# The softmax normalisation of 16 attention units moved from a pass over the rows into the turn by the identity

### Which function is being tuned?

```python
sc = jnp.einsum('bshd,bmhd->bhsm', qh, kh).astype(jnp.float32) * MEM_HEAD_DIM ** -0.5
p = jax.nn.softmax(sc, axis=-1)
o = jnp.einsum('bhsm,bmhd->bshd', p, vh.astype(jnp.float32))
...
sc = jnp.where(mask, sc, -jnp.inf)          # dilated branch
m = jnp.max(sc, axis=-1, keepdims=True)
p = jnp.exp(sc - m)
den = jnp.sum(p, axis=-1, keepdims=True)
o = jnp.einsum('bhrnqk,bhrnkd->bhrnqd', p, vb.astype(jnp.float32)) / den
...
o = jnp.sum(wts[..., None] * outs, axis=0)  # weights: softmax over the groups' lse
```

### What does the change do?

The rows of exponentials are left unnormalised. VectorE writes the identity, multiplied row by row by the reciprocal sums, into one of two new 128x128 tiles. TensorE's turn becomes a matrix product of the block of exponentials with that tile. The tiles lie in a region of which the first use before came after attention.

```diff
@@ mixer's tiles
     g.U, g.lora, g.amask = cut(U, i=NT), cut(lora, k=2), cut(amask, g=3)
+    g.scaled_ident = cut(U[:, 0:2 * P], u=2)
@@ mixer_vector, each unit u
             own.link(nc.vector.reciprocal(s[:, 3:4], s[:, 2:3]))
-            ts(sc, sc, s[:, 3:4], None, ALU.mult).then_inc(sem("probs_set"), 1)
+            ts(g.scaled_ident[:, u % 2], ident, s[:, 3:4], None, ALU.mult).then_inc(sem("probs_set"), 1)
@@ mixer_tensor, attend(u)
             for b in range(blocks):
-                ins = tr(bank(6, 2)[:, b * P:(b + 1) * P], g.sc2[:, u % 2, b * P:(b + 1) * P], ident)
+                ins = mm(bank(6, 2)[:, b * P:(b + 1) * P], g.sc2[:, u % 2, b * P:(b + 1) * P],
+                         g.scaled_ident[:, u % 2], start=True, stop=True)
             ins.then_inc(sem("probs_turned"), 1)
```

### Where does the old version spend its time?

One profiled execution on the slowest core, in us unless ns is written; L12 is line 12 of the kernel. 1 busy time (PEld: TensorE's weight loads), 2 busy tenths in 40 slices (PEclk: granted clock), 3 DMA queues, 4 the chain that ended last, 5 costly groups with the idle time before them and its releaser, 6 DMA issues.

```text
span 1406.3 us, 21550 instructions
## 1 busy us (share of the span) xinstructions
PE 1306.5 (93%) x9049; PEld 707.6 (50%) x9049; DVE 358.8 (26%) x866; ACT 310.0 (22%) x507; POOL 29.5 (2%) x62
## 2 busy tenths in 40 slices
PE   7999998999999899999899989999999999988997
PEld 6887777788779534333333333333333343333332
DVE  3337854422335412111211111111211121111211
ACT  2130122332111122212321132112211222112221
POOL 4000100000010000000000000000000000000000
PEclk9999999999999999999999999999999999999999
DMA  8634341111208789999999999999999999999996
GB/s 284 194 125 150 95 145 60 61 62 62 92 31 325 312 364 423 427 427 426 427 428 427 428 428 428 429 428 429 427 429 427 428 429 428 428 427 428 428 428 264
DMA packets 71503, 453.28 MB, mean 322 GB/s; under 512 B 4168, under 2 KB 43164, under 8 KB 46876
## 3 DMA queue, kind: packets, MB, share of 16 engines
q1 hardware_dynamic: 70700, 450.91, 78.1%
q0 software_dynamic: 704, 1.61, 0.4%
q10 hardware_dynamic: 48, 0.01, 0.0%
HBM read 451.46 MB, written 1.05 MB: 322 GB/s over the span
## 4 chain that ended last, share of the span: by engine, by line
PE 82%; DMA 10%; issue 4%; ACT 2%; DVE 2%; POOL 0%; ACTq 0%; DVEq 0%; SPq 0%; POOLq 0%
PE banks L1728 26%; PE banks L1741 14%; PE banks L935 9%; PE banks L994 6%; DMA arena<-w 5%; DMA shared_arena<-w 5%; PE banks L1716 4%; PE banks L1697 3%; PE banks L1751 3%; PE banks L933 2%; PE banks L1244 2%; PE banks L1081 2%; PE banks L1116 2%; ACT arena L1603 1%; PE banks L1185 1%
## 5 line engine op out<-in xcount | busy, mean ns | idle before, releaser
L1728 PE MATMUL banks<-shared_arena 128*64 128x512 f32 x1280 | 293.5, 607 | 2.7 <-DMA shared_arena<-w 1.9
L1520 DVE TENSOR_TENSOR arena<-banks,shared_arena 128x512 f32<-128x512 f32 x64 | 44.0, 687 | 739.0 <-PE banks L1751 739.0
L1728 PEld LDWEIGHTS banks<-shared_arena 128*64 128x64 f32 x1280 | 89.6, 137 | 195.4 <-issue 187.4
L1728 PE MATMUL banks<-arena,shared_arena 128*64 128x512 f32 x768 | 171.6, 595 | 3.1 <-DMA arena<-w 3.1
L1741 PE MATMUL banks<-shared_arena 128*64 128x512 f32 x640 | 146.2, 597 | 16.7 <-DVE arena L1494 11.1
L1603 ACT ACT_TABLE_LOAD x32 | 41.1, 1283 | 481.4 <-PE banks L1728 481.4
L1728 PEld LDWEIGHTS banks<-arena,shared_arena 128*64 128x64 f32 x768 | 53.3, 137 | 117.0 <-issue 109.5
L935 PE MATMUL banks<-arena 128*128 128x256 f32 x480 | 107.5, 386 | 1.1 <-DMA arena<-w_in 1.1
L935 PEld LDWEIGHTS banks<-arena 128*128 128x128 f32 x480 | 93.2, 195 | 16.4 <-issue 2.0
L994 PE MATMUL banks<-arena 128*128 128x256 f32 x384 | 92.5, 386 | 0.8 <-ACT shared_arena L831 0.8
L1741 PE MATMUL banks<-arena,shared_arena 128*64 128x512 f32 x384 | 87.7, 598 | 5.2 <-DVE arena L1494 5.2
(11 more groups left out here) (322 smaller groups left out, 1147.4 us busy)
## 6 DMA issues: line engine op xcount, KB each, us to landing
shared_arena<-w SPq DMA_DIRECT2D x120, 2048.0 KB, 24.7
arena<-w SPq DMA_DIRECT2D x72, 2048.0 KB, 25.4
arena<-w_in SPq DMA_DIRECT2D x30, 1024.0 KB, 5.2
arena<-w_mem_kv SPq DMA_DIRECT2D x4, 1024.0 KB, 5.0
arena<-w_out SPq DMA_DIRECT2D x4, 1024.0 KB, 5.1
arena<-p_mem SPq DMA_DIRECT2D x2, 1024.0 KB, 5.2
arena<-p_rwkv SPq DMA_DIRECT2D x2, 1024.0 KB, 5.1
arena<-x SPq DMA_DIRECT2D x2, 512.0 KB, 4.1
```

Source lines behind the costliest of these rows:

```text
L1520: tt(cut(g.hb.rearrange("p a n -> p (a n)"), k=8), cut(bank(TURN_BANK[h]), k=8), bias.unsqueeze(2).broadcast_to([P, 8, CAP]), ALU.add).the ...
L1728: ins = mm(bank(H_BANK[h])[CAP * gr:CAP * gr + CAP, :], g.x_cols[:, k, :], w[:, k % 2, h, gr], start=(k == 0), stop=(k == KD - 1))
```

### How fast was the old version?

| what | value |
|---|---|
| time, median of 3 runs | 1411.44 us (1406.67 to 1412.67) |
| time of the profiled execution | 1408.11 us |
| its span | 1406.3 us |
| TensorE (PE) busy | 1306.5 us, 93% |
| VectorE (DVE) busy | 358.8 us, 26% |
| ScalarE (ACT) busy | 310.0 us, 22% |
| attention, 207 to 241 us: PE / DVE / ACT busy | 29.76 / 16.62 / 11.09 us |
| attention, 241 to 273 us: PE / DVE / ACT busy | 30.07 / 16.53 / 10.19 us |
| granted TensorE clock in both stretches | 1.00 |
| DMA share in the two stretches | 0.29 and 0.10 |

### What did the forecast say?

TensorE was taken to pace attention: 6.5 us of added products less 2 us of saved VectorE waits made it 4.5 us later, handed on in full to the end. The forecast time was 1416 us, range 1411 to 1421 us.

### Faster or slower?

New time over old: 1.0028, so close to no change.

| | before | after |
|---|---|---|
| time, median of 20 runs each | 1407.28 us (1403.18 to 1412.67) | 1412.07 us (1406.90 to 1415.24) |
| ratio of after to before | | 1.0028, 95% interval 1.0017 to 1.0039 |
| profiled execution, its span | 1408.11 us, 1406.3 us | 1413.03 us, 1411.3 us |
| TensorE instructions (matmul) | 9049 | 9101 |
| TensorE busy | 1306.5 us | 1311.8 us |

The medians differ by 4.8 us (1412.07 - 1407.28). The ratio, with its interval the measure to go by, stands for 3.9 us, between 2.4 and 5.5, so the kernel is slower, clear of the noise. The 52 turned blocks became 104 instructions.

A forecast was written before the change was run, and what follows sets the result against it.

The forecast's parts named there:

- the 4.5 us: Attention: 6.5 us of added TensorE work less 2 us of saved VectorE waits, so attention ends 4.5 us later.
- within 0.5%: Whole kernel: time changes by at most 0.5%, chance 0.73; faster by more 0.04, slower by more 0.23.
- the roughly 2 us taken off for VectorE's shorter pass: Before large turns in dilated units: a 128-wide pass removes most of TensorE's wait, minus 1.5 to 2.4 us.
- TensorE sets the pace where the change acts: Attention's memory and dilated units: TensorE's chain sets the time, with a 0.47 us copy wait in memory units.
- products would add 6.5 us: Turns of attention: two instructions per block add 2.6 us in memory, 1.3 in small dilated, 2.6 in large units.
- The memory figure: Eight memory units: two blocks go from 0.38 us turned to 0.71 us as products, 0.33 us more each.
- The large turns: Four large dilated units: six blocks go from 0.88 us to 1.54 us as twelve products, 0.66 us more each.
- the delay is handed on: Behind attention: the later end of attention moves the weight stream and the kernel's end in full.
- The steady 427 GB/s: Weight stream: runs at a steady 427 GB/s from slice 13 to the end, after slices of 31 to 92 GB/s.
- The rival, 0.18 us for each product in every turn: All turns: 104 products take 18.7 us against 8.8, adding 9.9 us, time about 1419.5 us; no separate chance given.

The follow-up runs named there:

- the kernel with the narrow pass alone: Against the kernel before: VectorE writes the scaled identity, the turn stays a one-instruction transposition with the plain identity, normalisation left out; 1402.76 us, ratio 0.9965.

### Why was the prediction near in its sum and wrong in its base and its call?

The main cause of the slowdown is the second TensorE instruction per turned block. A turn by transposition is one instruction and a product in fp32 is two; 52 blocks make 52 more instructions in a stage that TensorE paces, and attention grew from 75.6 to 80.2 us, 4.6 us, against a slowdown of 4.8 us by the medians and 3.9 us by the ratio (1.0028, 1.0017 to 1.0039). With only the product put in, the pass over the rows untouched, attention already grew by 4.9 us. With each product issued twice it grew by 11.1 us more than with the change, 0.107 us for each instruction.

The step that failed is the last one, from the sum to the forecast, in two places. The first is the base: the 4.5 us were added to 1411.44 us, the median of three runs of which two ran high; 20 runs gave 1407.28. The forecast of 1416 us was thus 3.9 us above the measured 1412.07, nearly as much as the whole change, and against the measured base it stands for a slowdown of 0.62%, over twice the measured 0.28%. The second is the call, "within 0.5%" with a chance of 0.73. The measured 0.28% lies in that band, but the band is centred on no change, and no change is outside the measured interval. The sum of 4.5 us, 0.3%, had a definite sign; the prediction gives no reason for not forecasting it as a small slowdown.

Inside the sum one mechanism was off too, though its size was near: the roughly 2 us taken off for VectorE's shorter pass. The time did come back (1.7 us), but the pass earned only 0.3 us of it. The steps one by one:

- That TensorE sets the pace where the change acts: shown. The doubled products went into attention in full.
- That products would add 6.5 us, as 2.6 in memory units, 1.3 in small dilated ones and 2.6 in large ones: near in total, off in its parts, and the total is near partly by luck, since the errors cancel. The turns got longer by 0.23 us in eight memory units (0.38 to 0.61), 0.39 in four small ones (0.55 to 0.94) and 0.72 in four large ones (0.88 to 1.60), which is 1.8 + 1.6 + 2.9 = 6.3 us. The memory figure had been taken from a group of four products that started after an idle wait of 0.47 us and took 0.71 us; behind other work, where their first weight load starts 0.22 us ahead of them, the same four take 0.61 us. The large turns had been sized on weights of 64 columns.
- That VectorE's shorter pass saves about 2 us: the time regained was 6.3 - 4.6 = 1.7 us. With the product put in and the long pass kept, 6.3 - 4.9 = 1.4 us came back all the same, because the longer small turn fills the wait ahead of the large one: from the start of a small turn to the start of the next large one it took 4.21 us before (257.11 to 261.32) and 4.26 us with the product (259.63 to 263.89), though the small turn had grown by 0.39 us. The shorter pass added 0.3 us, at the ends of the stage, where TensorE still waits: 0.41 us in place of 0.75 before the last large turn. Alone, with short turns, it gave 1.4 us. So the two effects don't add: +4.9 and -1.4 would be +3.5, and both together made +4.6.
- That the delay is handed on: shown, 904.1 to 905.2 us from the first down projection to the end in six kernels. The steady 427 GB/s begin at the 17th of the 40 slices, not at the 13th; slices 13 to 16 have 325, 312, 364 and 423. The conclusion does not depend on it.
- The rival, 0.18 us for each product in every turn: out, twelve took 1.60 us, where 0.18 us each would make 2.2.

The Trainium skill, in "FP8 and Floating Point Precision", section "TensorE Precision Notes", says that true fp32 takes four passes through the array. The runs agree with it: with one clock period per column, which is assumed here, four passes of 128 columns at the higher clock level of 2.4 GHz are an estimate of 0.213 us from that page's four passes, and each product issued once more cost its two instructions, 2 x 0.107 = 0.214 us.

### What carries over to other kernels?

Count instructions before trading a transposition for an fp32 product: here each turned block of 128x128 went from one instruction to two, 0.12 us more (6.3 us over 52 blocks) in a chain that TensorE paces, while all that shortening the vector pass could give by itself was 1.4 us. When a change lengthens the work ahead of a wait and shortens what the wait is for, each alone has its own price and the two don't add; read the order of the chain to see which one fills the gap. A small sum with a sign and every step on the critical path deserves that sign in the forecast. The base under it has to be known better than the sum is large: three runs put it 4.2 us too high here (1411.44 against 1407.28).

### What did the runs show of the hardware that was not expected?

Runs of one kernel differ mostly by how much time TensorE spends at its lower clock level. In every one of the six profiled executions the granted clock of windows of 2.5 us fell to between 0.50 and 0.58 somewhere in 137.5 to 145 us and to 0.50, the level of 1.2 GHz, between 465 and 490 us; in five of six also between 380 and 405 us, and in the one of the change twice more between 482.5 and 502.5 us, where 16 instructions of expert products took 5.32 us in place of 3.82. In the profile of the kernel before, the drops near 140, 382 and 470 us came just after TensorE had waited 1.91, 1.49 and 1.89 us for VectorE, but the one near 397 us did not, and with every product issued twice a wait of 1.5 us between 375 and 411 us brought no drop. What decides it is thus open. The granted clock of a run goes with its time: 18 of the 20 runs of the changed kernel took 1405.1 to 1405.8 us of span at 0.996, 1407.3 to 1410.5 at 0.994 and 1411.3 to 1413.0 at 0.992. This accounts for most of the ratio of 0.9965 of the kernel with the narrow pass alone, about 5 us less, though its attention stage was only 1.4 us shorter: its runs had a mean clock of 0.9952 against 0.9932 of the runs of before beside them, which at 1.44 us per 0.001 is 2.9 us. Why the variants were granted a slightly higher clock than the kernel before is open; it wasn't tried.
